# Two stages with seven products per pair: another order of input parts, first weights and bank copies, one gate copied out, activations a whole pair behind

## What was changed

In both stages the high and low parts of the first pair's P1 and P2 weights, and ScalarE's copies of the first banks, come before the third and fourth group of input parts; the input's P7 and P4 parts may be written once TensorE has read the fourth chunk in the last quarter of `quad`, not at its end. GpSimd's sums for pair 1 wait for the input's low parts of P5. In the FFN the gate of block 0 is copied from PSUM to SBUF; a second tile takes odd blocks' activations (`gelu_tile`); and in pair i all taps, Gelu, gating and parts are those of block i + 1, both halves, in place of one half of i + 1 and one of i + 2.

```diff
+        yt_odd = at("yt_odd", AT_M + 16 * KIB, [2, HALF])
...
+        def gelu_tile(f, hf):
+
+            return (yt, yt_odd)[f % 2][:, hf, :]
+
+        def first_gate(hf):
+
+            return X[:, 6 + hf, HALF:T]
...
                     pool.wait_ge(seven_in[i % 2], at("seven_in", q, i))
+                    if i == 1:
+                        pool.wait_ge(dve_done, at("token_lo", q, P5, QK - 1))
...
+                        if (first, hf, k) == (0, 1, QK - 1):
+                            ins.then_inc(pe_done, 1)
+                            step(pe_done, "b12_read", u)
...
                 products(P6, False, False)
-                if i < 2 and q == U_FFN:
-                    pe.wait_ge(dve_done, at("fz", i, 1))
+                if i == 0 and q == U_FFN:
+                    pe.wait_ge(act_done, at("first_gate", 1))
+                elif i == 1 and q == U_FFN:
+                    pe.wait_ge(dve_done, at("fz", 1, 1))
...
                 if which in (P7, P4):
-                    act.wait_ge(pe_done, at("unit", q + 1, 1))
+                    act.wait_ge(pe_done, at("b12_read", q))
...
                 elif n == 2 and q == U_FFN and i:
-                    act.wait_ge(dve_done, at("fz", i + 1, 0))
+                    act.wait_ge(dve_done, at("fz", i + 1, 1))
```

ScalarE, input projection, start:

```diff
                 weight_high(q, 0, P4)
-                token_high(q, P5, 0)
-                token_high(q, P6, 0)
+                for c in range(2):
+                    token_high(q, P5, c)
+                    token_high(q, P6, c)
                 weight_high(q, 0, P6)
                 weight_high(q, 0, P5)
-                token_high(q, P5, 1)
-                token_high(q, P6, 1)
-                weight_high(q, 0, P7)
-                weight_high(q, 0, P3)
-                for c in (2, 3):
-                    token_high(q, P5, c)
-                    token_high(q, P6, c)
                 weight_high(q, 0, P1)
                 weight_high(q, 0, P2)
                 for row in range(2):
                     in2_copy(-2, row)
+                for c in (2, 3):
+                    token_high(q, P5, c)
+                    token_high(q, P6, c)
+                weight_high(q, 0, P7)
+                weight_high(q, 0, P3)
                 for c in range(QK):
                     token_high(q, P7, c)
-                snap(q, 0, 0)
                 for c in range(QK):
                     token_high(q, P4, c)
+                snap(q, 0, 0)
```

VectorE, FFN, the start and the loop after:

```diff
             weight_low(q, 0, P6)
             weight_low(q, 0, P5)
+            weight_low(q, 0, P1)
+            weight_low(q, 0, P2)
             token_sums(q, 2)
+            token_sums(q, 3)
             weight_low(q, 0, P7)
             weight_low(q, 0, P3)
...
+            for i in range(1, SEVENS[q]):
                 f = i + 2
...
+                weight_low(q, i + 1, P1)
+                weight_low(q, i, P3)
+                for hf in range(2):
+                    other_taps(f - 1, hf)
+                block_sum(q, i, 0, 0)
+                weight_low(q, i + 1, P2)
+                for hf in range(2):
+                    gated(f - 1, hf)
+                weight_low(q, i + 1, P6)
+                weight_low(q, i + 1, P5)
+                for hf in range(2):
+                    z_low(f - 1, hf)
+                block_sum(q, i, 1, 1)
                 weight_low(q, i + 1, P7)
                 block_sum(q, i, 1, 0)
-                gated(f, 0)
                 weight_low(q, i + 1, P4)
-                z_low(f, 0)
                 block_sum(q, i, 0, 1)
```

ScalarE's loop of the FFN changes in the same way:

```diff
                 snap(q, i, 0)
                 weight_high(q, i + 1, P1)
                 weight_high(q, i, P3)
-                gelu(f - 1, 1)
-                z_high(f - 1, 1)
+                if i == 1:
+                    for first in (1, 0):
+                        for hf in range(2):
+                            z_high(first, hf)
+                else:
+                    for hf in range(2):
+                        first_tap(f - 1, hf)
                 weight_high(q, i + 1, P2)
-                first_tap(f, 0)
-                z_store(f - 1)
                 snap(q, i, 1)
+                if i == 1:
+                    for hf in range(2):
+                        first_tap(f - 1, hf)
+                    z_store(0)
+                    z_store(1)
+                for hf in range(2):
+                    gelu(f - 1, hf)
                 weight_high(q, i + 1, P6)
-                gelu(f, 0)
                 weight_high(q, i + 1, P5)
+                if i > 1:
+                    for hf in range(2):
+                        z_high(f - 1, hf)
                 snap(q, i, 2)
```

More of the change, by code:

```diff
@@ L1797, in down @@
                 if hf == 0 and g == 0:
-                    pe.wait_ge(dve_done, at("fz", FC - 2, 1) if n < 4 else at("block", U_FFN, SEVENS[U_FFN] - 1, 0, 1))
+                    pe.wait_ge(dve_done, at("block", U_FFN, SEVENS[U_FFN] - 2, 0, 1) if n < 4 else at("block", U_FFN, SEVENS[U_FFN] - 1, 0, 1))
                 if hf == 1 and g == 0:
@@ L2355, in first_copies, with first_gates @@
                 names[("free", u)] = names[("fa", f, 1)]
+            def first_gates(u):
+                for hf in range(2):
+                    act.wait_ge(pe_done, at("unit", u, 1))
+                    act.wait_ge(x_half[1], at("x_half", U_FFN, 1))
+                    act.wait_ge(dve_done, at("lo", "n2", 15))
+                    act.wait_ge(act_done, now(act_done))
+                    act.activation(first_gate(hf), PS[:, bank(u, hf), :], ACT.Copy).then_inc(act_done, 1)
+                    step(act_done, "first_gate", hf)
+                names[("free", u)] = names[("first_gate", 1)]
             def gelu(f, hf):
@@ L2360, in gelu @@
                 act.wait_ge(act_done, now(act_done))
-                act.activation(yt[:, hf, :], yt[:, hf, :], ACT.Gelu).then_inc(act_done, 1)
+                act.activation(gelu_tile(f, hf), gelu_tile(f, hf), ACT.Gelu).then_inc(act_done, 1)
                 step(act_done, "fg", f, hf)
@@ L2371, in z_high @@
                 act.wait_ge(act_done, now(act_done))
-                act.activation(z_part(f, 0, hf), yt[:, hf, :], ACT.Copy).then_inc(act_done, 1)
+                act.activation(z_part(f, 0, hf), gelu_tile(f, hf), ACT.Copy).then_inc(act_done, 1)
                 step(act_done, "fh", f, hf)
@@ L2387, in first_tap @@
                     act.wait_ge(dve_done, at("block", U_FFN, f - 2, 0, hf))
-                if f:
-                    act.wait_ge(dve_done, at("fl", f - 1, hf))
+                if f >= 2:
+                    act.wait_ge(dve_done, at("fl", f - 2, hf))
                 act.wait_ge(act_done, now(act_done))
                 w, b = C["conv_w_2"] + 2 * FC + f, C["conv_b_2"] + f
-                act.activation(yt[:, hf, :], M[0][:, hf * HALF:(hf + 1) * HALF], ACT.Identity, bias=cols[:, b:b + 1],
+                act.activation(gelu_tile(f, hf), M[0][:, hf * HALF:(hf + 1) * HALF], ACT.Identity, bias=cols[:, b:b + 1],
                                scale=cols[:, w:w + 1]).then_inc(act_done, 1)
@@ L2397, in _ @@
             weight_high(q, 0, P4)
-            token_high(q, P5, 0)
-            token_high(q, P6, 0)
+            for c in range(2):
+                token_high(q, P5, c)
+                token_high(q, P6, c)
             weight_high(q, 0, P6)
             weight_high(q, 0, P5)
[L2402 to L2405, removed]
+            weight_high(q, 0, P1)
+            weight_high(q, 0, P2)
+            first_copies(*CLASSIC[0])
+            first_gates(U_FFN + 3)
             for c in (2, 3):
@@ L2408, in _ @@
                 token_high(q, P6, c)
-            weight_high(q, 0, P1)
-            weight_high(q, 0, P2)
-            first_copies(*CLASSIC[0])
+            weight_high(q, 0, P7)
+            weight_high(q, 0, P3)
             for hf in range(2):
                 first_tap(0, hf)
+            for c in range(QK):
+                token_high(q, P7, c)
+            for c in range(QK):
+                token_high(q, P4, c)
+            snap(q, 0, 0)
+            weight_high(q, 1, P1)
+            weight_high(q, 1, P2)
+            snap(q, 0, 1)
+            weight_high(q, 1, P6)
+            weight_high(q, 1, P5)
+            snap(q, 0, 2)
+            first_copies(*CLASSIC[1])
+            for hf in range(2):
+                first_tap(1, hf)
             for hf in range(2):
                 gelu(0, hf)
[L2416 to L2432, removed]
+            weight_high(q, 1, P7)
+            weight_high(q, 1, P4)
             for hf in range(2):
                 gelu(1, hf)
[L2435 to L2443, removed]
             for i in range(1, SEVENS[q]):
@@ L2460, in _ @@
                 weight_high(q, i + 1, P4)
[L2461 to L2464, removed]
+                if i == 1:
+                    for hf in range(2):
+                        z_high(f - 1, hf)
+                z_store(f - 1)
+            for hf in range(2):
+                first_tap(FC - 1, hf)
+            for hf in range(2):
```

(76 more changed lines are left out.)

## The program it belongs to

```python
proj = h @ w_in[l]                      # 1024 x 4352: qa ka va qd kd vd ga gd
...
def _conv_ffn(h, w_up, conv_w, conv_b, w_down):
    u = h @ w_up                        # 1024 x 5632
    a, g = jnp.split(u, 2, axis=-1)
    s = a.shape[1]
    ap = jnp.pad(a, ((0, 0), (CONV_WIDTH - 1, 0), (0, 0)))
    a = ap[:, 0:s] * conv_w[0] + ap[:, 1:s + 1] * conv_w[1] + ap[:, 2:s + 2] * conv_w[2] + conv_b
    return (jax.nn.gelu(a, approximate=False) * g) @ w_down
```

## Where the time went without the edit

| | |
|---|---|
| median of three runs | 2781.86 us |
| profiled execution | 2779.05 us, span 2777.2 us, mean granted clock 0.974 |
| TensorE matmul / weight load busy | 2594.6 us (93%) / 2157.6 us (78%) |
| VectorE / ScalarE / GpSimd busy | 1548.2 / 1110.3 / 854.9 us |
| matmuls of the seven products (line 1739) | 2940 of them, 389 ns median each, pipelined, from 1354.8 to 2518 us |
| their share of the chain that ended last | 21% |
| input projection pairs | begin at 1354.8 us |
| FFN pairs | 2109.4 to 2518 us |

### One profiled run, no edit

How to read it: one execution, slowest core, us unless ns; L and a number is a source line. 1 busy time by engine, 2 the same in 40 slices (tenths; PEclk the granted TensorE clock), 3 DMA queues, 4 the chain that set the end, 5 groups by cost and what they waited for, 6 DMA issues and landing times.

```text
span 2777.2 us, 34668 instructions
## 1 busy us (share of the span) xinstructions
PE 2594.6 (93%) x12363; PEld 2157.6 (78%) x12363; DVE 1548.2 (56%) x2099; ACT 1110.3 (40%) x1866; POOL 854.9 (31%) x626
## 2 busy tenths in 40 slices
PE   3899999999999999999899988869997999999998
PEld 2688888788788799987788868757876888887887
DVE  5666665640325466657864428765568777772112
ACT  3400001421401588856544437660255555551000
POOL 1133332012233566620232220233102233225664
PEclk7999999999999999999999999999999999999999
DMA  5244443343266544435253347413242333338933
GB/s 216 80 148 137 137 143 115 100 161 133 84 215 194 141 107 107 107 125 159 91 184 113 116 119 191 175 39 122 76 145 68 114 106 107 118 96 303 294 90 123
DMA packets 375993, 374.81 MB, mean 135 GB/s; under 512 B 36068, under 2 KB 284301, under 8 KB 375693
## 3 DMA queue, kind: packets, MB, share of 16 engines
q1 hardware_dynamic: 345564, 303.90, 36.9%
q10 hardware_dynamic: 30256, 68.69, 6.6%
HBM read 286.55 MB, written 85.98 MB: 134 GB/s over the span
## 4 chain that ended last, share of the span: by engine, by line
PE 75%; DVE 12%; ACT 6%; DMA 4%; issue 1%; POOL 1%; SPq 0%; ACTq 0%; DVEq 0%; POOLq 0%
PE PS L1654 28%; PE PS L1739 21%; PE PS L1808 8%; PE PS L752 5%; PE PS L730 2%; PE PS L1721 2%; PE PS L1698 1%; DMA mod_raw<-in_w_ada 1%; PE PS L716 1%; PE PS L715 1%; DVE opBf L2847 1%; PE PS L1853 1%; ACT opA L1998 1%; ACT opBf L1994 1%; DVE M L2508 1%
## 5 line engine op out<-in xcount | busy, mean ns | idle before, releaser
L1654 PE MATMUL PS<-opA,w_hi 128*128 128x512 f32 x2304 | 722.1, 393 | 19.1 <-POOL w_lo L1473 13.7
L1654 PEld LDWEIGHTS PS<-opA,w_hi 128*128 128x128 f32 x2304 | 435.8, 189 | 113.5 <-POOL w_lo L1473 16.1
L1654 PE MATMUL PS<-opA,w_lo 128*128 128x512 f32 x1152 | 451.0, 391 | 0.0
L1468 POOL CAST w_hi<-w_raw 128x1024 fp32r<-128x1024 f32 (+1 forms) x120 | 123.6, 1030 | 776.1 <-PE PS L1654 467.4
L1739 PE MATMUL PS<-opB,Xr 128*128 128x512 f32 x1120 | 309.7, 394 | 15.0 <-ACT M L2173 15.0
L1473 POOL TENSOR_TENSOR w_lo<-w_raw,w_hi 128x1024 fp32r<-128x1024 f32 (+1 forms) x122 | 296.6, 2431 | 84.5 <-ACT w_hi L2053 74.9
L1739 PE MATMUL PS<-opA,Xr 128*128 128x512 f32 x980 | 278.7, 395 | 6.3 <-DVE M L2864 3.4
L2508 DVE SCALAR_TENSOR_TENSOR M<-mod_raw,small,M 128x512 f32<-128x512 f32 x168 | 176.0, 1048 | 162.3 <-DMA mod_raw<-in_w_ada 82.5
L1739 PEld LDWEIGHTS PS<-opB,Xr 128*128 128x128 f32 x1120 | 212.9, 190 | 61.2 <-ACT M L2173 16.3
L1654 PEld LDWEIGHTS PS<-opA,w_lo 128*128 128x128 f32 x1152 | 218.1, 189 | 45.1 <-issue 0.2
L1739 PEld LDWEIGHTS PS<-opA,Xr 128*128 128x128 f32 x980 | 184.1, 190 | 50.7 <-ACT M L2173 8.4
(11 more groups left out here) (241 smaller groups left out, 4687.8 us busy)
## 6 DMA issues: line engine op xcount, KB each, us to landing
mod_raw<-in_w_ada SPq DMA_DIRECT2D x96, 256.0 KB, 2.9
z_dram<-opB ACTq DMA_DIRECT2D x44, 512.0 KB, 3.9
w_raw<-in_a_w_in SPq DMA_DIRECT2D x32, 512.0 KB, 4.8
hin<-q_dram SPq DMA_DIRECT2D x64, 256.0 KB, 5.9
w_raw<-in_w_down SPq DMA_DIRECT2D x32, 512.0 KB, 4.3
opA<-z_dram SPq DMA_DIRECT2D x60, 256.0 KB, 5.1
mod_raw<-in_b_mod_w SPq DMA_DIRECT2D x48, 256.0 KB, 2.9
X<-x_dram SPq DMA_DIRECT2D x24, 512.0 KB, 7.5
```

The source lines that it names most:

```text
L1468: pool.tensor_copy(hi, raw).then_inc(pool_done, 1)
L1654: ins = pe.matmul(ps, w[:, k0 + k, :], rhs(part, k0 + k), start=(k == 0 and n == 0), stop=(k == chunks - 1 and n == 2))
```

## Timing with the edit

New time over old: 1.0144, so slower.

The changed kernel took 2821.26 us (median of 4 runs, 2818.24 to 2827.59) against 2780.68 us before (4 runs on the same chip): ratio 1.0144, 95% interval 1.0118 to 1.017. It is 41 us slower. The profiled execution's span grew from 2777.2 to 2818.8 us.

What follows compares the result with a forecast made beforehand. The prediction took TensorE to bound both changed stages, at 19.04 us per pair of seven products unless it waits. Its terms, 6 + 9 + 2 - 7, gave 10 to 11 us gained: 2771 us, range 2757 to 2788.

Steps and rivals of the forecast that it cites:

- The steady loop: FFN loop: fifteen VectorE operations end just where P3 begins, GpSimd collisions on top; 0.4 us per pair over 17 pairs, 7 us lost.
- The input projection: Start of that stage: weights and bank copies ahead of half the input parts remove TensorE's waits; about 6 us won.
- The start of the FFN stage: There, the copied gate and later activations unchain bank copies from the activation path until VectorE sets the pace; 9 us won.
- The end: End of the FFN stage: TensorE's wait of 2.63 us mostly goes; 2 us won.
- The strongest way to the other side: Collisions make every pair 1.5 us longer, 25 us lost against 17 won, giving 2790 us; chance of slower 0.20.
- the gains of 17 us: Wins at both stage starts and the end, 6 + 9 + 2 us, set against the loop's loss.

## Afterwards

### Why the prediction was wrong

The main cause of the measured outcome: in 16 of the 18 steady pairs of the FFN stage (pairs 2 to 19) TensorE now waits 1.87 us, and less in the last two, for one VectorE operation, the block sum that releases P3, the last of a pair's seven products. The new loop puts fourteen VectorE operations ahead of that sum, where ten stood before, and GpSimd's sums of weights collide with two groups of them. These pairs last 391.67 us in place of 350.27, which is 41.4 us, as much as the kernel lost (2821.26 against 2780.68 us). The kernel before with only that loop took 2819.66 us. The changed kernel with that one sum moved two operations forward took 2771.36 us, and with the order kept and GpSimd's sums held back until the block sum is done it took 2780.43 us. So it takes both, the longer order and the collisions in it.

- **The steady loop would cost 0.4 us per pair, 7 us in all. The mechanism was right; this term was mis-sized, and it decides the outcome.** It cost 2.3 us per pair, 41.4 us: 34 of the 50 us between the forecast of 2771 us and the measured time. The prediction counted fifteen operations (the sum included), gave them 0.80 us each and found that the sum ends just when P3 is due, 16.3 us into the pair. That holds: with GpSimd's sums kept out of this stretch it ended 16.4 us into a pair (16.65 in one, with a wait of 0.22 us), and the kernel took 2780.43 us. But the collisions were named and given 0.4 us with no row behind it. They measured 1.03 us on the four taps (4.21 for 3.18) and 0.89 on the two low parts (2.38 for 1.49), 1.9 us per pair, and the sum ended at 18.29 us. On a path with no slack nearly all of it is paid, in every pair.
- **The forecast left out what a wait costs beyond itself, TensorE's clock above all.** The prediction took 19.04 us for a pair without waits, and the 18 pairs are 49 us over 18 times that. The waits before P3 add up to 32.3 us in the waits view of the changed kernel. A pair with a wait of 1.87 us and the clock at full speed took 21.20 us (2257.01 to 2278.21), 2.16 more than 19.04: starting again after a wait costs another 0.29 us, some 5 us in 18 pairs. The other 11 to 12 us are the clock. In seven of the pairs P3 took 4.2 to 4.6 us after the wait and in the others 3.0, and a pair with a slow one took 22.81 us (2168.90 to 2191.71) in place of 21.20. The granted clock was 0.66 around a slow P3 and 1.00 right after (windows below): part of that stretch ran at 1.2 GHz, the rest at 2.4. From 2200 to 2480 us its mean was 0.97, and 1.00 in the kernel before. By "TensorE: Matmul & The Clock Gate" of the Trainium skill (What's actually happening), the array runs at 1.2 GHz when cold and at 2.4 GHz when busy; the trace agrees with the two levels.
- **The input projection would win 6 us. It won 0.75 us at most.** It began 5.0 us sooner, but P3 of pair 0 began at 1374.88 us against 1374.87, and P6 of pair 1 at 1385.67 against 1385.66; the work before the stage ran 0.75 us later in that execution. The prediction took the earlier start for a gain at the end. The new wait took GpSimd's sums off VectorE's sums of the input (eight in 5.78 us, where the last four alone took 5.76 before), but put them on its low parts (eight in 9.88 us, before 6.27), and ScalarE's copy for P3 stands behind the low parts and four store issues of 3.5 us. In one run with GpSimd's sums pushed later still, the low parts took 6.27 us again and the cost moved on to the low weights of pair 1. What each of these delays is worth was not shown beyond that run.
- **The start of the FFN stage would win 9 us. It won 0.2 us**: 58.5 us to pair 2 against 58.7. The forecast saw that VectorE sets the pace there, yet counted most of the old wait as won. The wait went from before P6 of pair 1 (11.28 us) to before its P3 (13.81 us), because first taps, Gelu and the product with the gate of block 2 now all stand ahead of the copy and the sum that P3 needs (the product with the gate ended at 2158.42 us, the copy began at 2158.50). With the sum moved ahead of the low parts that wait was 10.12 us.
- **The end would win 2 us.** The wait of 2.63 us there became 1.31 us before the last P3; this is small, and part of the 41.4 us above.
- **The strongest way to the other side was the right mechanism and still too small.** It said collisions, 1.5 us per pair, 2790 us. Pairs grew by 2.3 us, and the gains of 17 us set against it were not there: 41.4 less 0.2 is 41.2, beside 40.6 us measured.
- **One row was taken for more than it shows.** The prediction said that TensorE does not wait in the loop of the kernel before, so nothing was to be won there. Its matmuls were never idle, but after the first few a pair took some 19.2 us and not 19.04. With the block sum moved forward every pair but the last took 19.04 us and the 18 pairs 344.1 us, 6.2 us less than before.

Windows of the changed kernel around one long P3 and over the loop (length, busy of TensorE, weight loads, VectorE, ScalarE and GpSimd, granted clock, DMA share, GB/s):

```profile
2187.20:2192.20 5.00, 4.93 (x15) 3.93 (x16) 2.77 (x5) 0.00 (x0) 1.60 (x2) 0.66 0.72 248
2192.00:2197.00 5.00, 5.00 (x24) 4.14 (x23) 1.49 (x3) 2.02 (x4) 0.00 (x0) 1.00 0.68 186
...
2200.00:2480.00 280.00, 255.65 (x1077) 206.54 (x1076) 200.48 (x245) 132.33 (x205) 75.40 (x51) 0.97 0.31 98
```

The kernel before over the same stretch:

```profile
2200.00:2480.00 280.00, 279.79 (x1223) 228.25 (x1222) 215.66 (x276) 149.59 (x231) 83.62 (x59) 1.00 0.34 108
```

### What to carry to other kernels

When an order is changed in a loop, follow one turn as a closed path, from a product through the other engines back to the next product, and compare it with the bounding engine's own period; VectorE was busy 78% of the loop before (147.90 of 190 us) and still had no room for what was put ahead of one sum. On a path without slack price every collision from the longest durations of those operations in the trace, not from their mean: the trace of the kernel before had a low part of 1.77 us (at 2240.86) where 0.69 is usual. And place the operation that releases the bounding engine first: the same work with one sum two places earlier took 2771.36 us in place of 2821.26.

### What the runs showed of the hardware

Only some VectorE operations are slowed by GpSimd. In pairs 2 to 19 of the changed kernel the view by source line gives (duration in ns, min/median/max):

```profile
L2898 DVE TENSOR_TENSOR M<-M,PS x72: 686/687/690, 2169.1 to 2557.8; 128x512 f32<-128x512 f32 x72
...
L3020 DVE TENSOR_TENSOR opB<-yt,opB x18: 691/693/1587, 2206.8 to 2556.2; 128x512 fp32r<-128x512 f32 x18
...
L3031 DVE SCALAR_TENSOR_TENSOR yt_odd<-M,cols,yt_odd x36: 749/752/1790, 2174.9 to 2529.0; 128x512 f32<-128x512 f32 x18, 128x511 f32<-128x511 f32 x9, 128x510 f32<-128x510 f32 x9
```

The sums with one operand in PSUM never took more than 690 ns, and in the run with the sum between the two low parts one took 0.69 us in the midst of a GpSimd operation; those with both operands in SBUF took up to 1587 and 1790 ns in these rows, and a tap into the other tile up to 2767 ns. This fits what moving the block sum ahead of one low part was worth: 1.7 us (wait 1.87 to 0.19) and not 0.8. "SBUF — State Buffer" of the Trainium skill (SBUF: two separate sides) says that the port pair of the two engines is "an **exclusive lock**, not a bandwidth split", taken by VectorE for operations with two SBUF inputs. The traces agree in the main: in the changed kernel GpSimd's operation ended at 2273.93, and the low part that began at 2272.90 ended 0.56 us after that; a tap that began at 2262.99 ended 0.55 us after GpSimd's end at 2264.23. That is most of their usual 0.69 and 0.75 us, but not all of it, and the spans of GpSimd are rough.

Also, in the changed kernel, with a wait of TensorE of only 1.87 us in nearly each of its 21.8 us pairs, the granted clock fell in seven of 18 pairs and not in the others (0.97 from 2200 to 2480 us). In the kernel with the sum between the two low parts, whose waits are 0.19 us, it was 1.00 over the same stretch.
